# Phase 1 of a hybrid decoder trunk in 512-token tiles and one-chunk steps

**Profile.** One profiled execution on the slowest core, in us unless ns is written; L12 is line 12 of the kernel. 1 busy time (PEld: TensorE's weight loads), 2 busy tenths in 40 slices (PEclk: granted clock), 3 DMA queues, 4 the chain that ended last, 5 costly groups with the idle time before them and its releaser, 6 DMA issues.

```text
span 1168.8 us, 27129 instructions; the slowest of 8 cores (1157.4 to 1168.8 us)
## 1 busy us (share of the span) xinstructions
PE 1059.8 (91%) x8448; PEld 823.4 (70%) x8448; DVE 923.4 (79%) x1547; ACT 763.1 (65%) x1396; POOL 374.4 (32%) x680
## 2 busy tenths in 40 slices
PE   1767889969999999999999999999997999999994
PEld 0556778858888888888888888888883444444442
DVE  1689965849898998989889898898843777777775
ACT  1788855647777878768787787876721555555553
POOL 4755511222333332233222343232201333333331
PEclk9998999979999999999999999999998999999998
DMA  9999181350211202212021220100055455555542
GB/s 195 179 192 188 47 140 48 49 108 20 84 59 42 74 20 79 63 43 74 20 73 43 64 72 26 55 24 11 15 170 207 133 172 160 163 170 171 170 153 75
DMA packets 54557, 112.54 MB, mean 96 GB/s; under 512 B 5120, under 2 KB 26752, under 8 KB 54016
## 3 DMA queue, kind: packets, MB, share of 16 engines
q1 hardware_dynamic: 41424, 89.67, 23.7%
q0 software_dynamic: 12848, 21.11, 13.0%
q10 hardware_dynamic: 144, 0.04, 0.0%
HBM read 106.73 MB, written 29.88 MB: 117 GB/s over the span
## 4 chain that ended last, share of the span: by engine, by line
PE 56%; DVE 14%; issue 12%; DMA 8%; ACT 7%; POOL 1%; DVEq 1%; ACTq 0%; POOLq 0%; SPq 0%
PE ps L542 33%; PE qs L652 9%; PE qs L638 9%; DMA xin<-x 4%; DVE hT L825 2%; PE qs L659 2%; DMA m_scr<-mT 2%; ACT bx L725 2%; DVE bx L893 2%; DVE sgb L881 2%; DMA xT<-xT 2%; DVE thb L860 1%; DVE be L914 1%; DVE bx L957 1%; PE tp L668 1%
## 5 line engine op out<-in xcount | busy, mean ns | idle before, releaser
L542 PE MATMUL ps<-hT,w_f_sb 128*128 128x256 bf16 x3072 | 379.4, 279 | 26.9 <-DVE hT L825 21.6
L542 PEld LDWEIGHTS ps<-hT,w_f_sb 128*128 128x128 bf16 x3072 | 307.3, 100 | 70.1 <-issue 28.6
L542 PE MATMUL ps<-hT,w_m_sb 128*128 128x256 bf16 x2048 | 235.8, 272 | 12.2 <-DVE sgb L881 12.2
L893 DVE SCALAR_TENSOR_TENSOR bx<-xs,cst,bx 128x256 f32<-128x256 f32 x384 | 219.3, 636 | 30.4 <-ACT bx L725 29.8
L542 PEld LDWEIGHTS ps<-hT,w_m_sb 128*128 128x128 bf16 x2048 | 198.8, 98 | 40.5 <-issue 17.7
L495 POOL TENSOR_SCALAR be<-be 128x512 f32<-128x512 f32 x64 | 62.4, 975 | 239.3 <-ACT be L755 235.4
L652 PE MATMUL qs<-w_pg_sb,x1nT 128*128 128x512 bf16 x512 | 120.9, 379 | 2.6 <-ACT x1nT L801 2.6
L638 PE MATMUL qs<-w_out_sb,mI 128*128 128x512 bf16 x512 | 117.6, 384 | 6.0 <-DMA mI<-m_scr 4.7
L542 PE MATMUL ps<-ya,w_pl_sb 128*128 128x256 bf16 x1024 | 122.2, 273 | 0.0
L404 POOL TENSOR_SCALAR stat<-stat 128x1 f32<-128x1 f32 (+1 forms) x80 | 42.6, 533 | 222.3 <-ACT x1n L806 145.6
L542 PEld LDWEIGHTS ps<-ya,w_pl_sb 128*128 128x128 bf16 x1024 | 100.2, 98 | 11.6
(11 more groups left out here) (94 smaller groups left out, 1715.9 us busy)
## 6 DMA issues: line engine op xcount, KB each, us to landing
xT<-xT SPq DMA_DIRECT2D x64, 256.0 KB, 5.1
xr<-x SPq DMA_DIRECT2D x32, 512.0 KB, 3.6
y<-xr SPq DMA_DIRECT2D x32, 512.0 KB, 2.7
xin<-x SPq DMA_DIRECT2D x31, 512.0 KB, 3.9
m_scr<-mT SPq DMA_DIRECT2D x64, 128.0 KB, 1.7
mI<-m_scr SPq DMA_DIRECT2D x16, 512.0 KB, 4.9
w_f_sb<-w_in POOLq DMA_DIRECT2D x12, 512.0 KB, 29.9
w_m_sb<-w_in POOLq DMA_DIRECT2D x8, 512.0 KB, 48.8
```

The lines of the kernel that those rows point to most:

```text
L542: ins = e.matmul(bank[:, c, :], lhsT=w[:, blk + c, k, :], rhs=src[:, k, :], start=(k == 0), stop=(k == nk - 1))
L893: e.scalar_tensor_tensor(out=y[:, c, :], in0=x[:, c, tap:tap + T], scalar=col(CW + tap * 8 + 2 * s + c), in1=y[:, c, :], op0=ALU.mult, op1 ...
```

**Timings so far.**

| what | value |
|---|---|
| time, median of 3 | 1168.99 us (lowest 1167.89) |
| profiled execution | span 1168.8 us, the slowest of 8 cores (1157.4 to 1168.8) |
| PE busy | 1059.8 us, 91% of the span, 8448 matmuls |
| DVE busy | 923.4 us, 79% |
| ACT busy | 763.1 us, 65% |
| POOL busy | 374.4 us, 32% |
| chain that ended last | PE 56%, DVE 14%, issue 12%, DMA 8%, ACT 7% |
| software queue (GpSimd's, the casts) | 12848 packets, 21.11 MB, 13.0% of 16 engines' span |
| hardware queue (SyncE's) | 41424 packets, 89.67 MB, 23.7% of 16 engines' span |
| 512-column matmuls of phase 2, `w_out` | x512, 117.6 us busy |

**Computes.**

```python
h = rmsnorm(x, norm_g)                              # x: (16, 2048, 1024) float32
z = h @ w_in                                        # 1024 -> 5120 columns
xa, ga, xb, gb, ma, mb = split(z)                   # 1024, 1024, 512, 512, 1024, 1024
xa = causal_depthwise_conv(xa, conv_w, conv_b)      # 4 taps along the tokens
ya = rg_lru(xa, ...) * silu(ga)                     # two 128x128 gates a head, then a scan over tokens
yb = multiscale_pool(xb, pool_w, pool_scale) * silu(gb)   # window means of 2, 4, 8, 16 tokens
merged = sigmoid(ma) * (ya @ w_proj_lru) + sigmoid(mb) * (yb @ w_proj_pool)
x = x + merged @ w_out
gate = sigmoid(rmsnorm(x, ple_norm_g) @ w_ple_gate)
x = x + gate * (p @ w_ple_proj)
out = rmsnorm(x, final_g)
```

**Patch.** The tile has 512 tokens, there are 8 of them, and a step handles one chunk of 128 channels for 512 tokens; there are still 64 steps, and a matmul has 512 columns. VectorE, ScalarE and GpSimd get one 128x512 instruction where they had two of 128x256. The merge is 11 steps behind and is never doubled. The first tile's squares are taken from the transposed x and summed over partitions by a matmul with ones; the 1/rms of later tiles goes from GpSimd to DRAM and comes back broadcast to all partitions. `w_proj_lru` and `w_proj_pool` are cast into DRAM once and then streamed, one merge's block at a time, through three SBUF buffers (8 x 384 KB a tile), which makes room for the wider tiles.

```diff
-T = 256
+T = 512
-NQ = 4 * NT
-MLAG = 7
+NQ = 8 * NT
+MLAG = 11
...
+def norms(q):
+    j, s = q // 8 + 1, q % 8
+    if j >= NT:
+        return []
+    if j == 1:
+        return [(1, k) for k in {5: (0, 1), 6: (2, 3, 4), 7: (5, 6, 7)}.get(s, ())]
+    return [(j, k) for k in {4: (0, 1), 5: (2, 3), 6: (4, 5), 7: (6, 7)}.get(s, ())]
...
-        w_pl = sb("w_pl_sb", [128, 8, 8, 128], BF16)
-        w_pp = sb("w_pp_sb", [128, 8, 4, 128], BF16)
-        hT = [sb("hT%d" % i, [128, 8, T], BF16) for i in range(4)]
-        ya = [sb("ya%d" % i, [128, 8, T], BF16) for i in range(3)]
+        wp = [sb("wp%d" % i, [128, 12, 128], BF16) for i in range(3)]
+        hT = [sb("hT%d" % i, [128, 8, T], BF16) for i in range(3)]
+        x0 = sb("x0", [128, 8, T], F32)
...
+                def load_wp(n):
+                    if n < 8:
+                        e.wait_ge(d_scrp[n // 2], 32)
+                    if n >= 3:
+                        filled1(e, "pp", n - 3)
+                    e.dma_start(out=wp[n % 3][:], in_=scr_wp[n % 8]).then_inc(d_wp[n % 3], 16)
...
+                    j = rms_at(q)
+                    if j is not None:
+                        e.wait_ge(p_rs, 2 * j)
+                        e.dma_start(out=rs_scr[j], in_=stat1[:, 1, j, :]).then_inc(d_rs, 16)
...
+                        e.wait_ge(d_rs, 16 * j)
+                        e.dma_start(out=rbc[:], in_=rs_scr[j].rearrange("p b -> (p b)").partition_broadcast(128)).then_inc(d_rb, 16)
...
+                    if q <= 6:
+                        load_step(q + 4)
+                    if 3 <= q <= 6:
+                        cast_proj(q - 3)
+                        load_merge(q - 3)
...
-                    for c in range(2):
-                        for k in range(nk):
-                            ins = e.matmul(bank[:, c, :], lhsT=w[:, blk + c, k, :], rhs=src[:, k, :], start=(k == 0),
-                                           stop=(k == nk - 1))
+                    for k in range(nk):
+                        ins = e.matmul(bank[:], lhsT=w[:, k, :], rhs=src[:, k, :], start=(k == 0), stop=(k == nk - 1))
...
-                        for tap in range(3):
-                            for c in range(2):
-                                if tap == 0:
-                                    e.wait_ge(a_c3, 2 * q + c + 1)
-                                else:
-                                    e.wait_ge(v_cv, 6 * q + 2 * tap + c - 1)
-                                e.scalar_tensor_tensor(out=y[:, c, :], in0=x[:, c, tap:tap + T],
-                                                       scalar=col(CW + tap * 8 + 2 * s + c), in1=y[:, c, :], op0=ALU.mult,
-                                                       op1=ALU.add).then_inc(v_cv, 1)
+                    y = bx[q % 4]
+                    e.scalar_tensor_tensor(out=y[:], in0=xs[q % 2][:, i:i + T], scalar=col(CW + i * 8 + q % 8), in1=y[:],
+                                           op0=ALU.mult, op1=ALU.add).then_inc(v_cv, 1)
```

More of the change, by code:

```diff
@@ L31, with rows_at, rms_at @@
 NCST = 76
-HBA, HBX, HPSC, CH, MH, TMP = 76, 84, 92, 96, 104, 105
-def merges(q):
-    if q < MLAG + 4:
-        return []
-    if q < MLAG + 8:
-        return [q - MLAG - 4, q - MLAG]
-    return [q - MLAG] if q - MLAG < NQ else []
+HBA, HBX, HPSC, CH, MH, TMP, EP = 76, 84, 92, 96, 104, 105, 113
+ADDS = (0, 1, 3, 6, 10)
+def norms(q):
+    j, s = q // 8 + 1, q % 8
+    if j >= NT:
+        return []
+    if j == 1:
+        return [(1, k) for k in {5: (0, 1), 6: (2, 3, 4), 7: (5, 6, 7)}.get(s, ())]
+    return [(j, k) for k in {4: (0, 1), 5: (2, 3), 6: (4, 5), 7: (6, 7)}.get(s, ())]
+def rows_at(q):
+    if q < 5:
+        return q - 1 if q >= 1 else None
+    j, s = (q + 3) // 8 + 1, (q + 3) % 8
+    return 4 * (j - 1) + s if s < 4 and j < NT else None
+def rms_at(q):
+    if q == 5:
+        return 1
+    return q // 8 + 1 if q % 8 == 1 and q >= 9 and q // 8 + 1 < NT else None
 def ring1():
@@ L47, in ring1 @@
     for q in range(LAST):
+        n = q - MLAG
         names = []
-        if q % 4 == 2 and q // 4 + 1 < NT:
-            names.append(("rb", q // 4 + 1))
         if q < NQ:
             names.append(("xa", q))
-        if 0 <= q - RLAG < NQ:
-            names += [("r", q - RLAG), ("i", q - RLAG)]
+        if 0 <= q - 1 < NQ:
+            names += [("r", q - 1), ("i", q - 1)]
         if 0 <= q - GLAG < NQ:
             names.append(("ga", q - GLAG))
-        for n in merges(q)[:1]:
+        if n >= 0:
             names += [("ma", n), ("mb", n)]
@@ L62, in ring1 @@
             names.append(("pw", q // 2 - 1))
-        for n in merges(q)[:1]:
+        if n >= 0:
             names += [("pl", n), ("pp", n)]
-        for n in merges(q)[1:]:
-            names += [("ma", n), ("mb", n), ("pl", n), ("pp", n)]
         for name in names:
@@ L155, in build_program @@
             carry = sb1("carry", [128, NSEQ, 8], F32)
-            bank1 = [ps1("ps%d" % i, [128, 2, T], F32) for i in range(NB1)]
+            bank1 = [ps1("ps%d" % i, [128, T], F32) for i in range(NB1)]
         with ExitStack() as s2:
@@ L172, in build_program @@
             xr.append(sb2("xr4", [128, D], F32))
[L173 removed]
+            mI += [sb2("mI%d" % i, [128, 8, 256], BF16) for i in (1, 2)]
             th = [sb2("th%d" % i, [128, 512], F32) for i in range(2)]
@@ L206, in build_program @@
         use1, use2 = ring1(), ring2()
-        emptied1 = {}
+        emptied1 = {("rb", 0): (a_rb, 1)}
         for q in range(NQ):
-            emptied1["xa", q] = a_c3, 2 * q + 2
+            emptied1["xa", q] = a_c3, q + 1
             emptied1["ga", q] = v_tg, q + 1
[L212 to L223, removed]
+            emptied1["r", q] = a_thr, q + 1
+            emptied1["i", q] = a_thi, q + 1
+            emptied1["ma", q] = a_tm, 2 * q + 1
+            emptied1["mb", q] = a_tm, 2 * q + 2
+            emptied1["pl", q] = v_ma, q + 1
+            emptied1["pp", q] = v_mb, q + 1
         for g in range(NQ // 2):
@@ L235, in build_program @@
         by_place2 = {n: name for name, n in use2.items()}
+        norm_at = [c for q in range(NQ) for c in norms(q)]
+        norm_no = {c: n for n, c in enumerate(norm_at)}
         def filled1(e, what, i):
@@ L314, in load_m @@
                         e.wait_ge(full2[u % NB2], u // NB2 + 1)
[L315 to L324, removed]
-                for q in range(LAST + 1):
[L326 to L337, removed]
+                    e.dma_start(out=mI[j % 3][:], in_=m_scr[j]).then_inc(d_mi[j % 3], 16)
@@ new lines, in _ @@
+                for k in range(8):
+                    e.dma_start(out=x0[:, k, :], in_=xT_d[0, :, k, :]).then_inc(d_x0[k], 16)
+                e.wait_ge(v_h, 1)
+                load_rows(0)
+                for q in range(LAST + 1):
+                    n = q - MLAG
+                    if 0 <= n - 1 < NQ:
+                        store_m(n - 1)
+                    i = rows_at(q + 1)
+                    if i is not None and i >= 1:
+                        load_rows(i)
+                    if 0 <= n + 2 < NQ:
+                        load_wp(n + 2)
+                    j = rms_at(q)
+                    if j is not None:
+                        e.wait_ge(p_rs, 2 * j)
+                        e.dma_start(out=rs_scr[j], in_=stat1[:, 1, j, :]).then_inc(d_rs, 16)
+                    if q == 1:
+                        for k in range(3):
+                            load_xT(1, k)
+                    if j is not None:
+                        if j >= 2:
+                            e.wait_ge(v_h, 8 * j)
+                        e.wait_ge(d_rs, 16 * j)
+                        e.dma_start(out=rbc[:], in_=rs_scr[j].rearrange("p b -> (p b)").partition_broadcast(128)).then_inc(d_rb, 16)
+                    for c in norms(q):
+                        if norm_no[c] + 3 < len(norm_at):
+                            load_xT(*norm_at[norm_no[c] + 3])
@@ L434, in _ @@
+                e.dma_start(out=pw[:], in_=pw_d).then_inc(d_pw, 16)
+                load_step(2)
+                load_step(3)
+                e.memset(tha[:, 0:128], 0.0).then_inc(p_idf, 1)
+                e.wait_ge(p_idf, 1)
+                e.affine_select(out=tha[:, 0:128], in_=tha[:, 0:128], pattern=[[-1, 128]], compare_op=ALU.not_equal, fill=1.0,
+                                base=0, channel_multiplier=1).then_inc(p_idf, 1)
+                e.wait_ge(v_zero, 6)
                 halo_in(0)
-                load_f(GB, d_gb[0])
@@ new lines, in _ @@
+                    if 3 <= q <= 6:
+                        cast_proj(q - 3)
+                        load_merge(q - 3)
+                    if q == 20:
+                        e.dma_start(out=scr_wout, in_=w_out_d).then_inc(d_scrw, 16)
+                    if q == 22:
+                        e.dma_start(out=scr_wpe, in_=w_pe_d).then_inc(d_scrw, 16)
+                    if q == 24:
+                        e.dma_start(out=scr_wpg, in_=w_pg_d).then_inc(d_scrw, 16)
+                    m = rms_at(q)
```

(171 more changed lines are left out.)

459 lines of the change are left out of this document (180 added, 279 removed).

**Forecast.** TensorE was taken to bound phase 1's steady part, VectorE near it, and weight casts the first eleven steps. Phase 1 would end near 838 instead of 880 us, so 1169 - 40 = 1129 us, range 1098 to 1158.

**After the run.** Run time went up by 0.76%.

The changed kernel takes 1179.9 us (median of 5, lowest 1176.7) against 1169.3 us before. The ratio is 1.0076 with a 95% interval of 1.0053 to 1.0098: a little slower, where 1129 us was forecast. One run on each side (1214.5 us, with the cores of one die at a lower clock, and 1332.7 us) is not used in the ratio.

A forecast was written before the change was run, and what follows sets the result against it.

The forecast's parts named there:

- The wide matmuls: Steady part of phase 1, where TensorE is full: wider matmuls give little, 0 to 15 us booked.
- Halving VectorE's instructions: Taps, 468 to 702 us: 612 ns on 128x256, 679 ns on 128x512; about 30 us out of 234, off TensorE's path.
- Fewer gaps in the middle: TensorE idles 14.5 us between 234 and 468 us against 5 us later; 10 to 15 us booked for such gaps.
- Step 11 near 107 us: Start: weight casts bound the first eleven steps, 12.4 MB some 90 us, plus 18 us for x; 44 us lost.
- Two readings behind that step: Old kernel's start: waits of 21.6 us (hT) and 21.0 us (diagonal) removed by the change; 11 to 12 steps done at 117 us.
- the strongest way to a slower kernel: Start: projection casts and the 1/rms DRAM trip delay second tile's norms and first merges 30 us each beyond savings; about 1195 us.

**Why the prediction was wrong.**

What set the result. The new kernel is 0.8% slower because TensorE stands still from about 88 to 127 us (one wait of 39.2 us) until the second tile's 1/rms is there. Row loads through one buffer (9.8, 7.9, 12.4 and 16.2 us in the chain), the 2 KB store of the 1/rms (17.2 us) and its broadcast back (12.4 us) follow one another while the casts of the weights fill the DMA engines (busy 1.01 from 40 to 88 us). The load of 16.2 us is already the third tile's: SyncE's order puts it ahead of the store, which left at 93.2 us although the 1/rms was ready at 87.6 us. With the row loads, squares and both transfers of the second tile left out (it is then normed with the first tile's 1/rms) the kernel took 1142.4 us, 2.2% below the time before, against 1179.9 us with them; by the ratios to the kernel before, timed beside each run, that is 34 us. With the casts and merge weights issued three steps later and everything computed, it took 1158.5 us. No run moved the third tile's load behind the store; what that alone would bring is open.

**The wide matmuls (0 to 15 us booked): held, at the upper end.** From 468 to 702 us TensorE was busy 228.97 us for 2085 weight loads (one a matmul), 109.8 ns each, and is now busy 232.84 us for 1085, 214.6 ns each where two narrow ones took 219.6. Over the 3488 wide matmuls of phase 1 that is 17 us, just above the range booked. The Trainium skill, in "TensorE: Matmul & The Clock Gate", section "Wait — 56ns, not 53.3ns?", gives columns over 2.4 GHz and about 2.5 ns more for each matmul, by which an estimate of what the double width saves is 2.5 ns a pair. This trace shows 5.0 ns, in busy time with short gaps in it: the same sign and double the size.

**Halving VectorE's instructions (a tap pair from 1224 to 679 ns, 30 us of 234): mis-sized, with no loss seen from it.** The pair was sized by another instruction, one that reads PSUM. A tap on 128x512 took 969 ns busy (57.2 us for 59), so the pair fell by a fifth. VectorE's load for a step (19.0 steps before, 19.9 after, in the 234 us, at 109.5 and 54.5 matmuls a step) fell from 11.2 to 10.3 us, and TensorE idled only 1.2 us there.

**Fewer gaps in the middle (10 to 15 us): about held.** TensorE's idle time from 468 to 702 us fell from 5.0 to 1.2 us and from 234 to 468 us from 14.5 to 10.5 us, 8 us together. A step from 468 to 702 us takes 11.75 us where it took 12.29. From the first merge to phase 2 the kernel needs 714.2 us where it needed 748.0. The forecast had 731 us there (838 less 107), so this part came out better than forecast.

**Step 11 near 107 us: this is the step that failed.** Step 11, where the first merge starts, came at 181.9 us, 48 us later than in the kernel before (133.6) and not 27 earlier. That is 75 us behind the forecast, of which the middle and phase 2 gave back some 25. The forecast divided bytes by a rate: 12.4 MB of casts at 139 GB/s, and 18 us for x. That is a bound on throughput. It left out how long the second tile's norm takes to get its 1/rms while those casts run, and the change gives that norm a longer path. The tile needs 2 MB of rows and not 1 MB before any of it can be normed. The rows start at 30.2 us, after the first norm, where the old kernel issued its second tile's first rows at 10.2 us. And the trip through DRAM puts two more landings behind them. With about 1 us of work between transfers of 8 to 17 us, the start is as long as this chain is.

Two readings behind that step were wrong as well. The forecast took the old kernel's waits (21.6 us for the normed input `hT`, 21.0 us for the diagonal that carries 1/rms) as removed. Their longest parts, 12.1 and 13.9 us, are the wait for the first tile before the first matmul on the weights at 27.2 us; the new kernel waits 25.7 us there and starts that matmul at 30.3 us. And it took the old kernel to have done 11 to 12 steps by 117 us. It had done 495 matmuls by then, some 9 steps of 53, which agrees with its first merge at 133.6 us.

**"Delay the norms and first merges by 30 us each beyond what is saved" (the strongest way to a slower kernel, 1195 us): this is what happened**, in the path named: the first merge was 48 us later than in the kernel before. The time was 1179.9 and not 1195 us, as the middle gave 34 of the 48 us back.

**What the loss is made of.** How long the trip through DRAM takes depends on what runs beside it. The store of 2 KB landed in 17.2 us beside the casts, in 5.8 us with the casts later, and in 1.4 us at best in a later tile. The Trainium skill, in "DMA: Bandwidth & Descriptors", section "Queues, rings and completion order", says that each DMA engine takes turns between the queues that have work for it, a packet at a time, which fits a small transfer that is slow beside full queues; the runs show the effect of what runs beside it and not the turns themselves. With the 1/rms spread by a diagonal and a matmul as before and the rest changed, the kernel took 1164.8 us, 15 us less (11 by the ratios); with the casts later as well it took 1158.4 us, no less than with the casts later alone (1158.5 us). So the trip is dear only because of the casts. And 22 us more lie between the kernel with the diagonal (1164.8 us) and the one without the path (1142.4 us): the row loads and what they hold up, which no run took apart.

**The bytes may be the next limit.** With the path left out and the casts later, the time was 1143.6 us, no better than with the path left out alone, and the first merge came at 135.6 us, still 29 us behind the forecast. The third tile's rows (20.2 us), its store (15.4 us) and the first projection block (19.8 us) then stood in the chain. How far a start with shorter paths and fewer bytes would come down towards 107 us is open; no run had fewer weight bytes.

**The clock fell in the stall, but accounts for little of the loss.** The granted clock was 0.53 from 88 to 128 us, near the 1.2 GHz level, a stretch in which TensorE did next to nothing, and 0.83 from 128 to 175 us, where a matmul took 262 ns (29.34 us for 112) and not 215. That is 5 us over these matmuls. The kernel before paid nearly as much one stretch earlier, with 0.83 from 88 to 128 us: 133 ns for a matmul (28.01 us for 211) and not 110, also 5 us.

**What to carry to other kernels.**

At the start of a kernel, follow the chain of transfers to the first use of the second tile, and price each link with the landing time of that very stretch, not with bytes over a rate or with the median of the page: a transfer of 2 KB took 17 us there. Follow the order of issue as well: here a load for the third tile stood ahead of the second tile's store, which left 5.6 us after its data were ready. An intermediate result that goes through DRAM on a queue shared with prefetches delays the prefetches too, since an engine that waits for the store issues nothing else meanwhile: the loads of `xT` behind that wait landed 22 us after the store. And a wait that a change removes with its instruction should first be asked what it stands for: here the longest parts were the first tile's start, which the change kept, and the norm of the second tile got a longer way.

**What the runs showed of the hardware.**

Taking a wait away from the engine that shows it can leave the time nearly as it was: without VectorE's 27.7 us wait the kernel won 9 us, since SyncE's order carried the same delay. VectorE's tap, an instruction with two tensor inputs, both in SBUF, had a busy time of 969 ns on 128x512 in the steady part (median over the kernel 752 ns, longest 1874 ns), while one that reads PSUM took 682 ns; the narrow taps scattered as well, 479 ns at the median and 636 ns in the mean. The trace of the changed kernel says which taps are long. VectorE and GpSimd, 501 to 508 us (start, duration):

```profile
501.81 1.06 POOL L482 TENSOR_TENSOR pb<-xbs 128x526 f32<-128x526 f32 x1
...
504.49 1.31 POOL L488 TENSOR_TENSOR pb<-pb 128x520 f32<-128x520 f32 x1
...
504.82 1.53 DVE L797 SCALAR_TENSOR_TENSOR bx<-xs,cst,bx 128x512 f32<-128x512 f32 x1
...
506.94 0.74 DVE L797 SCALAR_TENSOR_TENSOR bx<-xs,cst,bx 128x512 f32<-128x512 f32 x1
```

Of 59 taps that the timeline lists singly between 236 and 812 us, the ten that ran beside GpSimd's sums of two tensors took 1.42 to 1.54 us, five beside a clamp and a copy on GpSimd took 1.10 us, and the other 44, beside no GpSimd work or a short piece of it, took 0.74 or 0.75 us. No run left the GpSimd work out, so this is a coincidence in time and not yet a cause shown.
